# Modulation vectors as row sums on VectorE, in a two-layer decoder trunk on eight cores

**Profiler page.** One profiled execution on the slowest core, in us unless ns is written; L12 is line 12 of the kernel. 1 busy time (PEld: TensorE's weight loads), 2 busy tenths in 40 slices (PEclk: granted clock), 3 DMA queues, 4 the chain that ended last, 5 costly groups with the idle time before them and its releaser, 6 DMA issues.

```text
span 3273.8 us, 50656 instructions; the slowest of 8 cores (3263.6 to 3273.8 us)
## 1 busy us (share of the span) xinstructions
PE 3063.3 (94%) x18596; PEld 1472.7 (45%) x18596; DVE 1341.7 (41%) x2804; ACT 1145.7 (35%) x1719; POOL 238.0 (7%) x370
## 2 busy tenths in 40 slices
PE   4899999888898999999999999999788899999998
PEld 1344444434444444444444444454344444444443
DVE  2332316475554442322253232356654435332326
ACT  3301015247666641110161101353576654401013
POOL 1000001021000000000000000011110000000000
PEclk8999999899999999999999999999899999999999
DMA  9446265502112553352523412170031143422202
GB/s 212 67 58 98 42 97 150 116 1 53 46 27 59 111 89 54 66 87 47 96 39 65 84 26 52 65 176 26 16 70 33 27 123 71 71 46 39 39 7 103
DMA packets 55759, 225.77 MB, mean 69 GB/s; under 512 B 9696, under 2 KB 16032, under 8 KB 50080
## 3 DMA queue, kind: packets, MB, share of 16 engines
q0 software_dynamic: 37472, 152.80, 28.5%
q1 hardware_dynamic: 18048, 69.74, 6.6%
HBM read 341.73 MB, written 25.17 MB: 112 GB/s over the span
## 4 chain that ended last, share of the span: by engine, by line
PE 87%; DVE 5%; issue 3%; ACT 2%; DMA 2%; DVEq 0%; POOL 0%; ACTq 0%; POOLq 0%; SPq 0%
PE ps L270 77%; PE ps L520 4%; PE ps L537 2%; ACT arena L642 2%; PE ps L303 1%; DVE arena L859 1%; DMA hs<-hT 1%; DMA arena<-ada_w 1%; DVE hT L859 1%; PE ps L523 1%; PE ps L289 1%; DVE arena L869 1%; DVE hT L869 0%; ACT nT L642 0%; DVE imp L869 0%
## 5 line engine op out<-in xcount | busy, mean ns | idle before, releaser
L270 PE MATMUL ps<-nT,arena 128*128 128x512 bf16 x7424 | 1661.5, 382 | 71.0 <-ACT nT L642 25.3
L642 ACT ACTIVATE arena<-ps 128x512 f32<-128x512 f32 (+8 forms) x1112 | 777.9, 731 | 1773.9 <-PE ps L270 1595.9
L270 PEld LDWEIGHTS ps<-nT,arena 128*128 128x128 bf16 x7424 | 721.6, 98 | 939.7 <-issue 105.9
L270 PE MATMUL ps<-arena 128*128 128x512 bf16 (+1 forms) x3840 | 814.1, 369 | 6.2 <-DVE hT L869 4.3
L859 DVE TENSOR_TENSOR arena<-arena,ps 128x512 bf16<-128x512 f32 x352 | 242.1, 688 | 975.1 <-PE ps L270 961.9
L270 PEld LDWEIGHTS ps<-arena 128*128 128x128 bf16 (+1 forms) x3840 | 363.1, 98 | 418.9 <-issue 7.6
L869 DVE SCALAR_TENSOR_TENSOR hT<-ps,der,hT 128x512 f32<-128x512 f32 x448 | 336.3, 751 | 368.8 <-PE ps L270 368.3
L537 PEld LDWEIGHTS ps<-hT,arena 128*128 128x128 bf16 x3296 | 160.8, 98 | 126.3 <-issue 29.3
L537 PE MATMUL ps<-hT,arena 128*128 128x65 bf16 x3296 | 176.1, 194 | 9.1 <-DVE hT L859 9.0
L520 PE MATMUL ps<-arena,hT 128*128 128x512 bf16 x560 | 175.6, 379 | 0.5
L642 ACT ACTIVATE nT<-arena,modT,der 128x512 bf16<-128x512 f32 x192 | 145.7, 804 | 34.0 <-DVE arena L859 33.5
(11 more groups left out here) (98 smaller groups left out, 1292.8 us busy)
## 6 DMA issues: line engine op xcount, KB each, us to landing
arena<-ffn_w_in POOLq DMA_DIRECT2D x88, 512.0 KB, 6.3
arena<-mixw POOLq DMA_DIRECT2D x80, 512.0 KB, 7.2
arena<-ada_w POOLq DMA_DIRECT2D x72, 512.0 KB, 8.0
arena<-ffn_w_out POOLq DMA_DIRECT2D x8, 2048.0 KB, 19.5
hs<-hT SPq DMA_DIRECT2D x8, 2048.0 KB, 8.9
hT<-hs SPq DMA_DIRECT2D x8, 2048.0 KB, 11.8
hT<-x SPq DMA_DIRECT2D x4, 2048.0 KB, 21.8
arena<-c_rope SPq DMA_DIRECT2D x16, 512.0 KB, 5.7
```

The costliest lines, as they stand in the source:

```text
L270: ins = e.matmul(out, lhsT=lhsT, rhs=rhs, start=(i == 0), stop=(i == len(pairs) - 1))
L642: e.activation(out=out, in_=in_, func=func, **kw).then_inc(*done("act_done", *names))
```

**Old kernel.**

- time of the kernel, two runs: 3270.65 and 3512.03 us (median 3391.34)
- profiled execution: 3275.7 us, span of its slowest core 3273.8 us
- TensorE busy: 3063.3 us (94%), 18596 matmuls
- VectorE busy: 1341.7 us (41%), 2804 instructions
- ScalarE busy: 1145.7 us (35%)
- GpSimd busy: 238.0 us (7%)
- modulation matmuls on TensorE: 1152, in 72 steps of 16
- chain that ended last: TensorE 87%, VectorE 5%, issue 3%, ScalarE 2%, DMA 2%

**Reference program.**

```python
D_MODEL, BATCH, SEQ, DEPTH, D_FF = 1024, 8, 2048, 2, 2816

for l in range(DEPTH):
    mod = (jax.nn.silu(c) @ ada_w[l] + ada_b[l]).reshape(B, 3, 3, 1, D)
    n = _modulate(_rmsnorm(h, norm_g[l, 0]), mod[:, 0, 0], mod[:, 0, 1])
    h = h + 0.5 * mod[:, 0, 2] * _swiglu(n, ffn_w_in[l, 0], ffn_w_out[l, 0])
    n = _modulate(_rmsnorm(h, norm_g[l, 1]), mod[:, 1, 0], mod[:, 1, 1])
    ...   # attention and spatial gating on n, merged, times mod[:, 1, 2], added to h
    n = _modulate(_rmsnorm(h, norm_g[l, 2]), mod[:, 2, 0], mod[:, 2, 1])
    h = h + 0.5 * mod[:, 2, 2] * _swiglu(n, ffn_w_in[l, 1], ffn_w_out[l, 1])
return _rmsnorm(h, final_g)
```

**Patch.** The first eight loads of layer 0 keep their layout and go to TensorE as before. The other 64 loads hold the matrix transposed: the 128 partitions are output channels, and a row has the 1024 weights of one output, twice per load. `silu(c)` is also computed as a row of 1024 bfloat16 values replicated on all partitions (`scrow`). VectorE multiplies half a load by that row and sums over the row in one instruction, and writes one column of `modT`; a load takes two such instructions, called halves. In the chunks one half follows the product of a token block; in the output stages two halves stand ahead of each of the blocks 1 to 3, in parts 0 and 1 only. The first four chunks after `FIRST` in layer 0 have two loads each (before, two chunks). The mask table has 128 columns instead of 512 and is read with a repeat of four; the selection table has the last 8 of its 16 query blocks.

```diff
@@ tensor_program
-            def mod_step(l, s):
-                sub, k = s // 12, s % 12
-                if k == 0:
-                    bank(7, "mod", l, sub, "n")
-                if k == 8:
-                    bank(7, "mod", l, sub, "g")
-                sv = weights("ada", l, s).rearrange("p (k f) -> p k f", k=8)
+            def mod_step(s):
+                if s == 0:
+                    bank(7, "mod")
+                sv = weights("ada", 0, s).rearrange("p (k f) -> p k f", k=8)
                 on.wait_ge(*point("scb"))
                 for fc in range(2):
                     j = s * 2 + fc
                     for kc in range(8):
                         ins = e.matmul(PS(7, 0, 128, j, j + 1), lhsT=sv[:, kc, fc * 128:(fc + 1) * 128],
                                        rhs=scb[:, kc:kc + 1], start=(kc == 0), stop=(kc == 7))
...
                     for c in range(max(c0, FIRST), c1):
-                        for _ in range(chunk_steps(l, i, c)):
-                            mod_next()
                         for tb in range(4):
-                            pair(part, c, tb)
+                            pair(c, tb)
...
                     for tb in range(4):
-                        for _ in range(out_steps(l, i, tb)):
-                            mod_next()
                         on.wait_ge(*point("g", l, i, c1 - 1, tb))
...
-                        ins = e.matmul(PS(b), lhsT=identb[:], rhs=mneg[:, mi, :], start=False, stop=True)
+                        ins = e.matmul(PS(b), lhsT=identb[:], rhs=mneg[:, mi, :].unsqueeze(1).broadcast_to([128, 4, 128]), start=False, stop=True)
...
-            state["pe_mod"] = [(0, s) for s in range(36)]
-            for _ in range(8):
-                mod_next()
+            for s in range(8):
+                mod_step(s)
...
-            return 0 if l and i else 2 if c < 6 and l == i == 0 else 1
-
-        def out_steps(l, i, tb):
-            return 0 if l and i or tb == 0 else 1
+            return 0 if l and i else 2 if c < 8 and l == i == 0 else 1
+
+        def out_steps(l, i, part, tb):
+            return 0 if l and i or tb == 0 or part == 2 else 1
@@ scalar_program
             squares((0, 0), 0, range(8))
+            on.wait_ge(*point("crow"))
+            act(scrow[:], crow, AF.Silu, ("scrow",))
             root((0, 0), 0)
@@ vector_program
-            def mods(n):
+            def mod_halves(n):
 
                 for _ in range(n):
-                    if state["v_mod"]:
-                        l, s = state["v_mod"].pop(0)
-                        if s % 12 in (7, 11):
-                            mod_end(l, s // 12, "n" if s % 12 == 7 else "g")
+                    if not state["v_mod"]:
+                        return
+                    l, s, fc = state["v_mod"].pop(0)
+                    w = slot_of(("ada", l, s))[:, fc * D:(fc + 1) * D]
+                    on.wait_ge(*point("w", "ada", l, s))
+                    on.wait_ge(*point("scrow"))
+                    j = 2 * s + fc
+                    e.scalar_tensor_tensor(out=w, in0=w, scalar=1.0, in1=scrow[:], op0=ALU.mult, op1=ALU.mult,
+                                           accum_out=modT[l][:, j:j + 1]).then_inc(
+                        *done("vec_done", *([("used", "ada", l, s)] if fc else [])))
+                    if fc and s % 12 in (7, 11):
+                        mod_end(l, s // 12, "n" if s % 12 == 7 else "g")
...
                     if tb == 0 and k >= 4 * FIRST:
-                        mods(chunk_steps(l, i, c))
+                        halves = 2 * chunk_steps(l, i, c)
                     on.wait_ge(*point("filled", "b", l, i, c, tb))
                     on.wait_ge(*point("drained", "a", l, i, c, tb))
                     tt(gbuf[:, tb, c - PARTS[part][0], :], av(SA + (k % 3) * 2 * KB, 2 * KB, F32),
                        PS(bank_of("b", l, i, c, tb)), ALU.mult, ("g", l, i, c, tb), ("drained", "b", l, i, c, tb))
+                    if halves:
+                        mod_halves(1)
+                        halves -= 1
...
                     for tb2 in range(4):
-                        mods(out_steps(l, i, tb2))
+                        mod_halves(2 * out_steps(l, i, part, tb2))
                         on.wait_ge(*point("der", l, sub, "g"))
...
-            state["v_mod"] = [(0, s) for s in range(36)]
+            state["v_mod"] = [(0, s, fc) for s in range(8, 36) for fc in range(2)]
             squares((0, 0), 0, range(8))
-            mods(8)
+            mod_end(0, 0, "n")
+            on.wait_ge(*point("scrow"))
             scaled((0, 0), 0, range(8))
@@ sync_program
                 e.dma_start(out=hv[:, tb, :, :], in_=x_d[tb]).then_inc(*landed(f"x_in{tb}", ("x", tb)))
+                if tb == 0:
+                    e.dma_start(out=crow, in_=crow_d.partition_broadcast(128)).then_inc(*landed("crow_in", ("crow",)))
@@ layout of the loads, on the host
+def _ada(w):
+
+    rows = w.reshape(2, D, 36, 2, 128).transpose(0, 2, 4, 3, 1).reshape(2, 36, 128, 2048).copy()
+    rows[0, :8] = _slots(w[:1], np.arange(2048))[0]
+    return rows
```

More of the change, by code:

```diff
@@ L136, in build_program @@
     cT_d = dram("cT", [128, 8])
+    crow_d = dram("crow", [D])
     ada_w_d = dram("ada_w", [2, 36, 128, 2048])
@@ L154, in build_program @@
     tri_d = dram("c_tri", [128, 128], BF16)
-    mneg_d = dram("c_mneg", [128, 2, 512], BF16)
+    mneg_d = dram("c_mneg", [128, 2, 128], BF16)
     krows_d = dram("c_krows", [32, 2, S], BF16)
     vcc_d = dram("c_vcc", [128, 33], BF16)
-    fv_d = dram("c_fv", [128, 16, 2, 32])
+    fv_d = dram("c_fv", [128, 8, 2, 32])
     identb_d = dram("c_identb", [128, 128], BF16)
@@ L171, in build_program @@
         tri = sb("tri", [128, 128], BF16)
-        mneg = sb("mneg", [128, 2, 512], BF16)
-        fv = sb("fv", [128, 16, 2, 32], F32)
+        mneg = sb("mneg", [128, 2, 128], BF16)
+        fv = sb("fv", [128, 8, 2, 32], F32)
         identb = sb("identb", [128, 128], BF16)
@@ L181, in build_program @@
         scb = sb("scb", [128, 8], BF16)
+        scrow = sb("scrow", [128, D], BF16)
         ada_bT = sb("ada_bTs", [128, 2, 72], F32)
@@ L207, in build_program @@
         for name in ("pe_done", "act_done", "vec_done", "pool_done", "const_in", "attn_in", "gm_in_hw",
-                     "mix_in_sw", "gm_in_sw", "v_in_sw", "k_in", "w1_in", "w1_copied", "rope_in0", "rope_in1", "h_out0", "h_out1", "h_out2", "h_out3", "h_in0", "h_in1",
+                     "mix_in_sw", "gm_in_sw", "v_in_sw", "crow_in", "k_in", "w1_in", "w1_copied", "rope_in0", "rope_in1", "h_out0", "h_out1", "h_out2", "h_out3", "h_in0", "h_in1",
                      "h_in2", "h_in3", "shift_in0", "shift_in1", "out_stored", "x_in0", "x_in1", "x_in2", "x_in3", "wo_in",
@@ L290, in mod_step @@
                                        rhs=scb[:, kc:kc + 1], start=(kc == 0), stop=(kc == 7))
[L291 to L296, removed]
+                ins.then_inc(*done("pe_done", ("used", "ada", 0, s), *([("filled", "mod")] if s == 7 else [])))
             def stats(tag, tb):
@@ L305, in ffn, with pair @@
             def ffn(l, i, sub, tag):
-                def pair(part, c, tb):
+                def pair(c, tb):
                     load = ("win", l, i, c)
@@ L342, in ffn @@
                                 stats(tag, tb - 1)
-            def mod_next():
-                if state["pe_mod"]:
-                    mod_step(*state["pe_mod"].pop(0))
             def project(l):
@@ L613, in tensor_program @@
                 ffn(l, 0, 0, (l, 1))
[L614 to L617, removed]
                 project(l)
@@ L874, in mod_end @@
                 on.wait_ge(*point("small"))
[L875 to L878, removed]
+                cols = slice(sub * 24 + c0, sub * 24 + c1)
+                if (l, sub, part) == (0, 0, "n"):
+                    on.wait_ge(*point("filled", "mod"))
+                    tt(modT[l][:, cols], PS(7, 0, 128, 0, 16), ada_bT[:, l, cols], ALU.add,
+                       ("mod", l, sub, part), ("drained", "mod"))
+                else:
+                    on.wait_ge(*point("used", "ada", l, sub * 12 + c1 // 2 - 1))
+                    tt(modT[l][:, cols], modT[l][:, cols], ada_bT[:, l, cols], ALU.add, ("mod", l, sub, part))
+                on.wait_ge(*point("mod", l, sub, part))
                 if part == "n":
@@ L918, in ffn @@
             def ffn(l, i, sub, tag):
+                halves = 0
                 for k, (c, tb) in enumerate(chunk_order()):
@@ L1062, in cmp_out @@
                     on.wait_ge(*point("im3", l, a))
-                    tt(impf[:], imp[:], fv[:, qt, 1, :], ALU.mult, ("if0", l, a))
+                    tt(impf[:], imp[:], fv[:, qt - 8, 1, :], ALU.mult, ("if0", l, a))
                     on.wait_ge(*point("if0", l, a))
-                    tt(impf[:], impf[:], fv[:, qt, 0, :], ALU.add, ("if1", l, a))
+                    tt(impf[:], impf[:], fv[:, qt - 8, 0, :], ALU.add, ("if1", l, a))
                     on.wait_ge(*point("if1", l, a))
```

(14 more changed lines are left out.)

**Effect.** The edit saved 0.7% of the run time.

The changed kernel took 3250.5 to 3255.4 us and the kernel before 3270.7 to 3280.8 us. The ratio is 0.993, with a 95% interval of 0.9917 to 0.9943: 0.7% or some 23 us faster, a gain that is clear of the noise and smaller than 2%.

A forecast was written before the change was run, and what follows sets the result against it. The prediction took the kernel to be bound by TensorE where the change acts. It summed 3273 - 24 (steps removed) + 2 (longer front) = 3251 us, range 3238 to 3274 us.

The forecast's parts named there:

- 64 steps leave TensorE at 0.38 us each, 24 us in all: Feed-forward stages: 36 modulation steps of layer 1 and 28 of layer 0 leave TensorE's chain, 24 us gone.
- VectorE's sums fit beside TensorE: Chunk and output blocks: 128 row sums, 1.3 us each, some 165 us in all, fit beside TensorE's matmuls.
- The way to a slower kernel: Output blocks: VectorE's in-order queue holds up TensorE by 30 sums, 39 us, time near 3290 us; no separate chance given.
- The slots of the modulation loads come free later, and the weights are still there in time: Weight loads: slots come free up to four chunk blocks later, but loads run about two chunks ahead; weights in time.
- The front: Start of the kernel, where TensorE waits for eight modulation loads: the replicated row adds 0.5 MB, an estimated 2 us.
- The activation of the row, with a table load of 1.28 us, fits into ScalarE's gap: Front, on ScalarE: the replicated row's activation with its table load fits into a gap of 20.41 us.
- Smaller tables bring nothing: Table loads: the smaller tables save only transfers that nobody waits for.

**Why the prediction was right.**

The kernel became 0.7% faster because 64 modulation steps of 16 one-column matmuls, 0.38 us each and all on TensorE's chain, were taken off it. That is shown by putting them back on TensorE with everything else of the change left in: the two stretches that hold them (the first feed-forward stage of layer 0, and the second of layer 0 with the first of layer 1) grew again from 446.4 to 457.6 us and from 996.3 to 1011.1 us, against 457.0 and 1010.4 us in the kernel before, and the time returned to 3278.9 us in one execution, against 3273 to 3277 us.

- *64 steps leave TensorE at 0.38 us each, 24 us in all.* Right. The stretches that had 26 and 36 of the steps became 10.6 and 14.1 us shorter, 24.7 us together; 62 x 0.38 is 23.6 us. The price of a step was read from the chain of waits and not from the 163 ns that the profile gives for one such matmul: 16 of them take 0.38 us, 24 ns each, since they overlap. The Trainium skill's page "TensorE: Matmul & The Clock Gate", section "Back-to-back issue gap", states a floor of about 25 ns for matmuls of 1 to 64 columns at the full clock, and this case's 24 ns, at a granted clock of 1.00 between 200 and 400 us, agree with it. That is also why a change that took 1024 of 18596 matmuls away, 5.5% of the instructions, gave 0.7% of the time.
- *VectorE's sums fit beside TensorE.* Right. They were estimated at 1.3 us each and 165 us in all; one takes 1.22 us and all of them 154.8 us, and each is followed by an accumulator read of 0.08 us. With the sums cut to 8 elements the two stretches stayed at 446.0 and 996.8 us, and with each sum done twice at 445.6 and 996.1 us.
- *The way to a slower kernel: the sums in VectorE's queue delay TensorE in the output blocks by their full 39 us, 3290 us.* It did not happen. With each sum done twice such a block has 4 sums, VectorE is busy for 10.36 us of the block's 10.4 us, and TensorE still runs the 192 matmuls of four blocks in 41.60 us without a gap.
- *The slots of the modulation loads come free later, and the weights are still there in time.* The weights were in time: the chain of core 0 is one piece of 649 weight matmuls from 160 to 300 us, with no wait for a load. By how much the slots came free later was not measured.
- *The front: 0.5 MB more among the first transfers, 2 us.* The mechanism was right and the size was too small: it was 3.3 us, and 2.9 us of it went away when that load was issued behind the eight modulation loads. The third modulation load bore most of it: TensorE waited 4.4 to 5.7 us for it on the eight cores, instead of 2.0 to 2.5 us in the kernel before. A better estimate was in the trace before: in the first 50 us the core's 16 DMA engines have a mean busy share of 0.97 and move 190 GB/s (179 GB/s in the changed kernel), so that 0.52 MB more would cost 2.8 us.
- *The activation of the row, with a table load of 1.28 us, fits into ScalarE's gap.* It fits: it took 1.06 us at 25.70 us, and the next work of ScalarE began at 45.25 us after 18.50 us idle. The table load that was allowed for did not come; only the one instruction was added (1720 instead of 1719).
- *Smaller tables bring nothing.* Not tested by themselves; in the kernel with the steps put back they are in, and it is no faster than the kernel before.

The sum of 3251 us came out beside runs of 3250.5 to 3255.4 us. That it is this close is in part luck. The front was 1.3 us longer than estimated, and two stretches on which the change has almost no bearing, the projections with the attention of layer 0 and everything behind the first store of layer 1, came out 2.5 us shorter and 3.9 us longer. What the runs confirm is the term of 24 us and that nothing of its size stands against it.

**What to carry to other kernels.**

Price small matmuls by the distance between two pieces of large ones on the chain, not by their count or their own durations: 16 one-column matmuls with their weight loads cost 0.38 us. Whether work moved to an engine that is 41% busy is free is counted block by block and not from its average: here 8 x 0.75 + 2 x 1.22 = 8.4 us of 10.4 us, so it fits. This count of durations is on the safe side, since instructions that do not wait overlap a little: with the sums doubled it gives 10.9 us, the trace shows 10.36 us, and nothing was lost. Doubling the moved work on the chip shows how near the edge is. A replicated operand costs its written size in transfers (0.52 MB, 2.9 us at the front): what is first needed some 90 us after the first weight matmul should not be loaded among the transfers for which the first matmul waits.

**What the runs showed of the hardware that was not expected.**

The sum over 1024 products of two bfloat16 rows takes 1218 ns, while a product of two bfloat16 tensors of the same size, the mask multiplied into `arena`, takes 685 ns, as long as a product of half as many float32 elements. Groups of VectorE in the changed kernel, core 0 (the sums are the first line, the mask is `tri`):

```profile
L884 DVE SCALAR_TENSOR_TENSOR arena<-arena,scrow 128x1024 bf16<-128x1024 bf16 x128 | 154.8, 1218 | 0.0
L842 DVE TENSOR_TENSOR arena<-hT,arena 128x512 f32<-128x512 f32 x192 | 124.9, 685 | 45.2 <-ACT arena L623 37.8 <-ACT nT L623 7.2
...
L842 DVE TENSOR_TENSOR arena<-arena,tri 128x1024 bf16<-128x1024 bf16 x2 | 1.4, 685 | 0.0
```

With 8 elements the sum took 159 ns, so 1016 elements cost 1059 ns, 1.04 ns each, for the three-operand form with an accumulator. The plain product of as many elements takes little more than half of the time. By the Trainium skill's page "VectorE: DVE Perf Modes", section "What auto-detection actually checks", the engine takes a doubled mode if every tensor is 16-bit with a step of one element, but a built-in operation is capped by what firmware enables for it. The 685 ns agree with the first half, and the 1218 ns are those of an operation that did not run in the doubled mode. Which of its parts prevents it (the third operand, or the float32 accumulator) was not measured.

The other thing is the spread between cores in the stretch from the first store to the first reload of layer 0, the projections and the first half of the attention. In one execution of the changed kernel it took 308.9 us on core 4 (500.0 to 808.9) and 314.5 us on core 3 (501.1 to 815.6); with the sums cut to 8 elements, 307.8 us on core 1 and 314.6 us on core 4. The last half of that attention, from the first reload to the last, took 267.8 to 268.0 us on all of these. A difference of 3 us elsewhere, like that of the front, is lost in it at the end. The granted clock of this stretch goes with it in part: in the changed kernel it is 0.96 on the three cores that took 308.9 to 309.5 us and 0.95 on the two that took 314.5 us. It is not all of it: the core with 307.8 us shows 0.95 as well. What makes the rest was not isolated.
